# Exp and Ln from one table set, inverse roots on ScalarE, in a layer of attention and product-key experts

## The chip, the cores and the metric

The kernel runs on one core of one Trainium2 chip. The time is device microseconds of a run; the median of three runs is given. The engines are PE (TensorE), DVE (VectorE), ACT (ScalarE), POOL (GpSimd) and SP (SyncE, which only issues transfers); each works through its own instructions in order, and they wait for each other on semaphores.

## The reference

One encoder layer in float32 for 1024 prompt tokens and 8 x 16 sample tokens (9 tiles of 128 tokens in all), width 1024:

```
a = rmsnorm(h)
qd, kd, vd, qs, ks, vs = a @ w_in                      # 6 groups of 512 columns, rope on qd and kd
diff = softmax(q1 k1) v - lam * softmax(q2 k2) v       # 8 heads, rmsnorm of each head (64 wide), * 0.8
sb   = exp(log_sigmoid(z) + sum over later keys of log_sigmoid(-z)) v      # 8 heads, stick-breaking
h += concat(diff, sb) @ w_out
c = rmsnorm(h);  q = c @ w_query                       # scores against 2 x 128 keys, top 16 of the sums
h += sum over 8 heads x 16 experts of softmax(top) * gelu(c . u[idx]) * v[idx]
h += (p @ w_ple) * sigmoid(rmsnorm(h) @ w_pgate)
y = rmsnorm(h)
```

Each token takes 128 rows of expert_u and 128 of expert_v, 4 KB each, by index. Every rmsnorm is x / sqrt(mean(x^2) + eps) * gain. log_sigmoid is computed from |z|: an Abs, an Exp of the negative, a Ln of one plus that.

## The kernel before

The long axis is the stream of expert rows. A *block* e is one tile of tokens with its 128 choices; for each choice r POOL issues an indirect transfer of 128 rows of expert_u (L752) and, 16 choices behind, of expert_v (L768). Four slots hold u rows and eight hold v rows; a gather waits until its slot was used. DVE takes the dot product of each u row with the token (L2021). After each *step* of 16 choices ACT applies Gelu (`raise_products`, L1509), DVE multiplies with the gates (`weigh`, L2050), and the v rows are summed: some by DVE (`add_row`, L2035, the choices of `vector_rows`), the others by PE as a matmul with a diagonal matrix (L956). ACT makes these diagonals (`spread`, L1521) in four buffers, two choices ahead of the row that the engine has reached.

All other work is placed between the rows by hand: in each engine's program `go(n)` lets the stream advance to choice n, and then a piece of other work stands. In block e (1 to 6) the first 64 choices carry the attention of tile e + 1, 16 for each of four pairs of heads (`attending_step`): scores on PE, maximum on DVE (L2286), Exp on ACT (`softmax_top`, L1622), for stick-breaking Abs, Exp, Ln (`log_term`, L1632 to L1634), a scan on DVE (L2305 to L2312), Exp again (`raise_stick`, L1656), transposes on PE (L1016) taken by ACT (L1643), and the product with the values (L1028). The tables of ACT are loaded by instructions that the compiler places ahead of an activation whose function is not in the set loaded last. The next 64 choices, from `route_at(e, 0)` on, carry the *route* of tile e + 1: norm of the heads, w_out, norm of the tokens, w_query, top 16. Block 7 has the sample tokens' attention instead, with 80 choices. Ahead of block 0 lie the projection of the first tiles and the attention of tiles 0 and 1 without a stream; the other tiles are projected in block 0 and at the start of block 1. In block 8, the *last stage*, each step of 16 choices carries the gate, the per-layer embedding and the final norm of one finished tile f (`square_sum`, `square_out`, `norm_sum`, `norm_out` on DVE, `open_gate` with a Sigmoid on ACT, L1981); the last tile follows at the end.

Each rmsnorm has three parts. DVE sums the squares and writes the mean (L2070 for eight heads, L2093 for the tokens, L2368 for the input, L2666 in the last stage). POOL raises it to the power -1/2, between its gathers and behind a wait for the mean: `power` (L739), `power_input` (L774), `root` (L810); the places are in POOL's `go` and below it. DVE waits for the root and scales (L2076, L2098, L2374, L2683, L2701).

## Time and profile before

| | |
|---|---|
| time, median of 3 runs | 3993.82 us (3982.38 to 3994.3) |
| profiled execution, first to last instruction (its span) | 3988.5 us |
| profiled execution, its own time | not recorded apart from the span |
| PE busy | 3232.1 us, 81% |
| DVE busy | 2872.6 us, 72% |
| POOL busy | 2516.2 us, 63% |
| ACT busy | 1199.1 us, 30% |
| DMA | 1380.75 MB, mean 346 GB/s |
| longest instruction groups outside PE | u gathers on POOL 1254.2 us, dots on DVE 1297.0 us, v gathers on POOL 1222.2 us |

Busy times are sums over the instructions of an engine, and a share near 80% does not say that the engine sets the time: an engine may wait and then catch up. The DMA share is the mean busy share of the core's 16 DMA engines. The chain of waits follows the work that ended last back through what released it; "issue" in it is time in which the engine waited for nothing that the profile shows.

### The profile page before, as it was taken

The page shows a single profiled execution, that of the slowest core. Times are in us where ns is not written, and L with a number is a line of the kernel's source. Part 1 is how long each engine was busy: PE and PEld are TensorE (multiplying, and loading weights), DVE is VectorE, ACT ScalarE, POOL GpSimd, SP SyncE. Part 2 cuts the span into 40 slices and gives each one's busy share as a digit, 9 for nine tenths or more (in the row PEclk, how much of TensorE's full clock was granted, in tenths as well). Part 3 has the DMA queues.
Part 4 walks back from the last instruction along what each step waited for, and adds up shares of the span by engine and source line. Part 5 has one row for each costly group of instructions (what it writes and reads, how often), then busy time and mean ns, then how long its engine had stood idle before and what let it go on. Part 6 is the DMA issues. An engine that isn't in the chain of part 4 may idle for free.

```text
span 3988.5 us, 33505 instructions
## 1 busy us (share of the span) xinstructions
PE 3232.1 (81%) x9308; PEld 1563.7 (39%) x9308; DVE 2872.6 (72%) x5788; ACT 1199.1 (30%) x2325; POOL 2516.2 (63%) x2355
## 2 busy tenths in 40 slices
PE   7776789985978887888889778978788886868877
PEld 3443334442424433443444244434443442323333
DVE  2257988765787687769686877687768687687775
ACT  2441121242125313522452155215431342111211
POOL 0004677655677677677677767675667666567774
PEclk9988999997999999999999999989899998889998
DMA  5247999989999999999999999999999999899996
GB/s 198 90 150 270 338 368 371 380 311 398 359 383 405 370 389 378 380 363 385 364 386 362 386 354 350 358 384 340 323 363 387 365 386 409 311 361 372 390 387 224
DMA packets 456951, 1380.75 MB, mean 346 GB/s; under 512 B 49216, under 2 KB 119744, under 8 KB 455744
## 3 DMA queue, kind: packets, MB, share of 16 engines
q0 software_dynamic: 331776, 1208.11, 78.5%
q1 hardware_dynamic: 98784, 147.78, 10.5%
q10 hardware_dynamic: 26208, 22.72, 1.7%
q8 instruction: 78, 1.28, 0.1%
q14 instruction: 105, 0.86, 0.1%
HBM read 1350.11 MB, written 28.31 MB: 346 GB/s over the span
## 4 chain that ended last, share of the span: by engine, by line
PE 39%; DMA 15%; POOL 14%; DVE 13%; issue 11%; ACT 7%; SPq 1%; ACTq 0%; DVEq 0%; POOLq 0%
PE sum_ps L956 14%; POOL v_ring L768 7%; POOL u_ring L752 7%; DMA u_ring<-expert_u_in,idx_tile 7%; PE z_ps L899 6%; DMA v_ring<-expert_v_in,idx_tile 6%; PE z_ps L851 4%; DVE u_ring L2021 3%; PE z_ps L998 3%; PE sum_ps L851 2%; DVE acc L2035 2%; PE pair_ps L1028 2%; PE pair_ps L1016 2%; DMA qd<-qk_turned 1%; DVE arena L2118 1%
## 5 line engine op out<-in xcount | busy, mean ns | idle before, releaser
L956 PE MATMUL sum_ps<-v_ring,diag 128*128 128x512 f32 x3100 | 1605.6, 653 | 399.9 <-DMA v_ring<-expert_v_in,idx_tile 348.3
L752 POOL DMA_INDIRECT u_ring<-expert_u_in,idx_tile x1152 | 1254.2, 1089 | 792.3 <-DVE dots L2021 476.0
L2021 DVE CUSTOM_DVE_ANT_0 u_ring<-u_ring,z_ps 128x1024 f32<-128x1024 f32 x1072 | 1297.0, 1217 | 401.7 <-DMA u_ring<-expert_u_in,idx_tile 337.0
L768 POOL DMA_INDIRECT v_ring<-expert_v_in,idx_tile x1152 | 1222.2, 1061 | 354.2 <-issue 330.2
L956 PEld LDWEIGHTS sum_ps<-v_ring,diag 128*128 128x128 f32 x3100 | 593.8, 206 | 1163.8 <-DMA v_ring<-expert_v_in,idx_tile 584.9
L2035 DVE SCALAR_TENSOR_TENSOR acc<-v_ring,coef,acc 128x1024 f32<-128x1024 f32 x368 | 472.7, 1284 | 8.6 <-DMA v_ring<-expert_v_in,idx_tile 8.5
L1521 ACT ACTIVATE diag<-ident,coef 128x128 f32<-128x128 f32 x775 | 290.0, 397 | 620.6 <-PE sum_ps L956 565.6
L851 PE MATMUL z_ps<-weights,arena 128*128 128x512 f32 x672 | 308.2, 609 | 18.3 <-ACT arena L1533 10.1
L899 PE MATMUL z_ps<-weights,arena 128*128 128x512 f32 x672 | 298.0, 597 | 1.1 <-ACT arena L1466 1.1
L2286 DVE TENSOR_REDUCE neg_max<-z_ps 128x1 f32<-128x128 f32 (+6 forms) x112 | 89.8, 802 | 192.4 <-PE z_ps L1000 192.1
L1016 PE MATMUL pair_ps<-ident,arena 128*128 128x128 f32 x576 | 109.9, 305 | 112.6 <-ACT arena L1656 90.8
L851 PEld LDWEIGHTS z_ps<-weights,arena 128*128 128x128 f32 x672 | 130.3, 197 | 178.9 <-issue 156.7
L899 PEld LDWEIGHTS z_ps<-weights,arena 128*128 128x128 f32 x672 | 127.6, 192 | 156.7 <-issue 152.8
L1622 ACT ACTIVATE arena<-z_ps,neg_max 128x128 f32<-128x128 f32 (+6 forms) x112 | 87.2, 779 | 336.7 <-DVE neg_max L2286 336.2
L1028 PE MATMUL pair_ps<-arena 128*128 128x64 f32 x1088 | 141.1, 277 | 43.3 <-ACT arena L1643 43.3
L1028 PEld LDWEIGHTS pair_ps<-arena 128*128 128x128 f32 x1088 | 138.3, 195 | 90.6 <-issue 62.9
L739 POOL TENSOR_TENSOR rstat<-rstat,minus_half 128x8 f32<-128x8 f32 (+1 forms) x18 | 20.1, 1116 | 223.2 <-DVE rstat L2070 141.3
L998 PE MATMUL z_ps<-arena,qd 128*128 128x512 f32 (+3 forms) x352 | 140.9, 512 | 23.7 <-DMA qd<-qk_turned 11.7
L1016 PEld LDWEIGHTS pair_ps<-ident,arena 128*128 128x128 f32 x576 | 77.9, 162 | 169.0 <-ACT arena L1656 99.8
L1509 ACT ACTIVATE gelus<-dots 128x16 f32<-128x16 f32 x72 | 15.5, 215 | 409.6 <-DVE dots L2021 409.4
L1643 ACT COPY arena<-pair_ps 128x512 f32<-128x512 f32 (+3 forms) x176 | 84.9, 483 | 153.9 <-PE pair_ps L1016 151.5
L1431 PE MATMUL pair_ps<-weights 128*128 128x512 f32 x288 | 129.0, 603 | 0.7 <-ACT weights L1973 0.7
(261 smaller groups left out, 3319.2 us busy)
## 6 DMA issues: line engine op xcount, KB each, us to landing
u_ring<-expert_u_in,idx_tile POOLq DMA_INDIRECT x1152, 6.8
v_ring<-expert_v_in,idx_tile POOLq DMA_INDIRECT x1152, 6.8
weights<-w_in_in SPq DMA_DIRECT2D x6, 2048.0 KB, 18.2
u_ring<-w_query_in SPq DMA_DIRECT2D x16, 512.0 KB, 4.7
v_ring<-w_query_in SPq DMA_DIRECT2D x16, 512.0 KB, 7.7
weights<-w_out_in SPq DMA_DIRECT2D x2, 4096.0 KB, 24.1
weights<-w_query_in SPq DMA_DIRECT2D x1, 8192.0 KB, 54.3
qk_turned<-arena ACTq DMA_DIRECT2D x28, 256.0 KB, 7.4
```

The costliest lines, as they stand in the source:

```text
L752: pool.indirect_dma_start(u_rows[r % U_RING][:, :], None, ins["expert_u"], bass.IndirectOffsetOnAxis(ap=idx_tile[:, e % 2, at:at + 1], axis=0)
L768: pool.indirect_dma_start(v_rows[g % V_RING][:, :], None, ins["expert_v"], bass.IndirectOffsetOnAxis(ap=idx_tile[:, e % 2, at:at + 1], axis=0)
L851: mm = nc.tensor.matmul(bank, home.aT[:, k, :], w_in[:, k, g * W:(g + 1) * W], start=(k == 0), stop=(k == KC - 1))
L899: mm = nc.tensor.matmul(acc_ps[:, bank, :], inT[:, k, :], weights[:, k, half * W:(half + 1) * W], start=(k == 0), stop=(k == KC - 1))
L956: mm = nc.tensor.matmul(sum_ps[:, half * W:(half + 1) * W], diag[:, by_tensor[g] % DIAGS, :], v_rows[g % V_RING][:, half * W:(half + 1) * ...
L998: nc.tensor.matmul(z[:, a:a + w], q, kt.rearrange("p j k -> p (j k)")[:, a:a + w], start=True, stop=a + w < width)
L1016: mm = nc.tensor.transpose(group_ps[:, (k - a) * P:(k - a + 1) * P], src[:, k * P:(k + 1) * P], const.ident)
L1028: mm = nc.tensor.matmul(out_ps[:, 64 * h:64 * h + 64], weights_turned(i)[:, k * P:(k + 1) * P], v[:, k, 64 * (h % 2):64 * (h % 2) + 64], s ...
L1431: mm = nc.tensor.matmul(gate_ps[:, n * W:(n + 1) * W], bT[:, k, :], w_gate[:, k, n * W:(n + 1) * W], start=(k == 0), stop=(k == KC - 1))
L1521: nc.scalar.mul(diag[:, j % DIAGS, :], const.ident, coef[:, (step - 1) % 2, g % TOP:g % TOP + 1]).then_inc(diag_done, 1)
L2021: nc.vector.tensor_tensor_reduce(row, row, c, 1.0, 0.0, ALU.mult, ALU.add, dots[:, s % 2, r % TOP:r % TOP + 1]).then_inc(u_used, 1)
L2035: nc.vector.scalar_tensor_tensor(acc[:, :], row, weight, acc[:, :], ALU.mult, ALU.add).then_inc(v_added, 1)
```

## The change

The three kinds of inverse root leave POOL, whose program becomes a plain sequence of gathers. ACT computes them as Exp(-0.5 * Ln(mean)) into the same places, with a wait for the mean ahead of the Ln and one on itself between Ln and Exp. The places on ACT: choices 4 and 11 of the route, before the seventh piece of the projection (`j == 6`) for the next tile's input, after the first 16 choices for tile 2, choice 4 of each step of the last stage, and by hand in the first two tiles and at the end. DVE refines each root with one Newton step (`refine`, three small chained instructions) after its wait for it, ahead of the scaling. `load_tables` writes ACT's table loads by hand, ahead of the wait of the activation that needs them: one set for Exp and Ln, one for Gelu, one for Sigmoid, each only when another set was loaded last in program order. The constant of -1/2 goes.

```diff
@@ -57,6 +57,7 @@
 PROJECTED = ROWS + 37
 PACE = ((-ROWS, 27), (-64, 48), (THIRD_PROJECTED, 48), (PROJECTED, 2 * USES * T))
 QUARTERS = 4
+EXP_AND_LN, GELU, SIGMOID = "natural_log_exp_and_others", "gelu_and_others", "sigmoid_and_others"
 SHOWN, ROWS_UNSHOWN, WIDE = 2, (22, 44, 2, 2, 2, 2, 2, 2, 2), 4
@@ -732,13 +733,6 @@
 
         @block.gpsimd
         def _(pool):
-            def power(t, n):
-
-                width = (8, 1)[n]
-                pool.wait_ge(mean_done, 2 * t + (n + 1))
-                nc.gpsimd.tensor_tensor(stat[:, 2, 0:width], stat[:, 1, 0:width],
-                                        const.minus_half.broadcast_to((P, width)), ALU.pow).then_inc(rstd_done, 1)
-
@@ -769,61 +763,14 @@
                                         bass.IndirectOffsetOnAxis(ap=idx_tile[:, e % 2, at:at + 1], axis=0)
                                         ).then_inc(v_in[g % V_RING], 16)
 
-            def power_input(t):
-                pool.wait_ge(p_mean_done, t + 1)
-                nc.gpsimd.tensor_tensor(p_stat[:, 2:3], p_stat[:, 1:2], const.minus_half, ALU.pow).then_inc(p_rstd_done, 1)
-
-            row = [-ROWS]
-
-            def go(end):
-                for r in range(row[0], end):
-                    if r >= 0:
-                        gather_u(r)
-                    if r >= TOP:
-                        gather_v(r - TOP)
-                    if r == TOP + U_RING - 1:
-                        power_input(EARLY)
-                    for t in range(EARLY + 1, T):
-                        if halves_by(r - U_RING) // 2 <= USES * (t - 1) + 4 < halves_by(r - U_RING + 1) // 2:
-                            power_input(t)
-                row[0] = max(row[0], end)
-
             nc.gpsimd.memset(qd[:, :, :], 0.0).then_inc(cleared, 1)
             nc.gpsimd.memset(qs[:, :, :], 0.0).then_inc(cleared, 1)
-            pool.wait_ge(filled, 1)
-            power_input(0)
-            power_input(1)
-            power(0, 0)
-            power(0, 1)
-            go(SECOND_HEADS + U_RING)
-            power(1, 0)
-            go(SECOND_TOKENS + U_RING)
-            power(1, 1)
-            for e in range(1, TP):
-                go(route_at(e, 2) + U_RING)
-                power(e + 1, 0)
-                go(route_at(e, 10) + U_RING)
-                power(e + 1, 1)
-
-            def root(n, count):
-                pool.wait_ge(f_mean_done, count)
-                nc.gpsimd.tensor_tensor(fstat[:, n, 2:3], fstat[:, n, 1:2], const.minus_half, ALU.pow
-                                        ).then_inc(f_rstd_done, 1)
-
-            for f in range(TP):
-                go(ROWS * TP + TOP * f + 7)
-                root(0, squares_in(f))
-                go(ROWS * TP + TOP * f + 10)
-                if f:
-                    root(1, squares_out(f - 1))
-                go(ROWS * TP + TOP * f + TOP)
-            for g in range(ROWS * T - TOP, ROWS * T - 4):
+            for r in range(ROWS * T):
+                gather_u(r)
+                if r >= TOP:
+                    gather_v(r - TOP)
+            for g in range(ROWS * T - TOP, ROWS * T):
                 gather_v(g)
-            root(1, squares_out(TP - 1))
-            for g in range(ROWS * T - 4, ROWS * T):
-                gather_v(g)
-            root(0, squares_in(TP))
-            root(1, squares_out(TP))
 
         @block.tensor
@@ -1454,12 +1401,33 @@
         @block.scalar
         def _(act):
             at = [0]
+            table_set = [None]
+
+            def load_tables(name):
+
+                if table_set[0] != name:
+                    nc.scalar.preload_act_table_set(name)
+                    table_set[0] = name
 
             def chain(done):
 
                 at[0] += 1
                 done.then_inc(act_self_done, 1)
                 act.wait_ge(act_self_done, at[0])
+
+            def power(t, n):
+
+                mean, root = (stat[:, k, 0:(8, 1)[n]] for k in (1, 2))
+                load_tables(EXP_AND_LN)
+                act.wait_ge(mean_done, 2 * t + (n + 1))
+                chain(nc.scalar.activation(root, mean, ACT.Ln))
+                nc.scalar.activation(root, root, ACT.Exp, scale=-0.5).then_inc(rstd_done, 1)
+
+            def power_input(t):
+                load_tables(EXP_AND_LN)
+                act.wait_ge(p_mean_done, t + 1)
+                chain(nc.scalar.activation(p_stat[:, 2:3], p_stat[:, 1:2], ACT.Ln))
+                nc.scalar.activation(p_stat[:, 2:3], p_stat[:, 2:3], ACT.Exp, scale=-0.5).then_inc(p_rstd_done, 1)
 
...
@@ -1495,16 +1463,19 @@
                 nc.scalar.copy(scores_of(t, g), query_banks(t)[1]).then_inc(scores_done, 1)
 
             def exponents(count, first=0, end=HEADS):
+                load_tables(EXP_AND_LN)
                 act.wait_ge(shifted, count)
                 nc.scalar.activation(expo[:, first:end, :], expo[:, first:end, :], ACT.Exp).then_inc(raised, 1)
 
             def quarter_exponents(t, g):
+                load_tables(EXP_AND_LN)
                 act.wait_ge(shifted, QUARTERS * t + g + 1)
                 terms = gate_tile[:, t % 2, 2 * TOP * g:2 * TOP * (g + 1)]
                 nc.scalar.activation(terms, terms, ACT.Exp).then_inc(raised, 1)
 
             def raise_products(step):
 
+                load_tables(GELU)
                 act.wait_ge(u_used, step * TOP)
...
@@ -1584,6 +1555,8 @@
             def take_to(end):
                 for q in range(use_done[0], end):
                     t, j = divmod(q, USES)
+                    if j == 6 and t + 1 < T and t + 1 != EARLY:
+                        power_input(t + 1)
...
@@ -1836,6 +1815,7 @@
             def route_first():
                 go(route_at(-1, 3))
                 take_out(-1, 3)
+                power(0, 0)
                 attend_second(0, 0)
                 attend_second(0, 1)
@@ -1846,6 +1826,7 @@
                 attend_second(0, 6)
                 attend_second(0, 8)
                 attend_second(1, 0)
+                power(0, 1)
                 attend_second(1, 1)
                 take_turned(0, 1)
...
@@ -1885,8 +1866,10 @@
                 take_out(0, 3)
 
             def route_second():
+                power(1, 0)
                 take_turned(1, 0)
                 quarter_exponents(0, 0)
+                power(1, 1)
                 take_turned(1, 1)
                 quarter_exponents(0, 1)
@@ -1901,6 +1884,8 @@
                     take_query_turned(1, g)
                     take_scores(1, g)
                 quarter_exponents(0, 3)
+                go(TOP)
+                power_input(EARLY)
                 go(SECOND_CHOSEN - 2)
...
@@ -1928,8 +1914,12 @@
                 go(route_at(e, 3))
                 if e < TP - 1:
                     take_out(e, 3)
+                go(route_at(e, 4))
+                power(t, 0)
                 go(route_at(e, 6))
                 take_turned(t, 0)
+                go(route_at(e, 11))
+                power(t, 1)
                 go(route_at(e, 14))
                 take_turned(t, 1)
...
@@ -1981,20 +1972,33 @@
                     nc.scalar.activation(gate_row[:, n * W:(n + 1) * W], gate_ps[:, n * W:(n + 1) * W], ACT.Sigmoid
                                          ).then_inc(gate_taken, 1)
 
+            def root(n, count):
+                load_tables(EXP_AND_LN)
+                act.wait_ge(f_mean_done, count)
+                chain(nc.scalar.activation(fstat[:, n, 2:3], fstat[:, n, 1:2], ACT.Ln))
+                nc.scalar.activation(fstat[:, n, 2:3], fstat[:, n, 2:3], ACT.Exp, scale=-0.5).then_inc(f_rstd_done, 1)
+
             go(ROWS * TP)
             show_c(TP)
             for f in range(TP):
+                go(ROWS * TP + TOP * f + 4)
+                root(0, squares_in(f))
+                if f:
+                    root(1, squares_out(f - 1))
                 go(ROWS * TP + TOP * f + 8)
                 take_p(f)
                 go(ROWS * TP + TOP * f + 10)
                 take_b(f)
                 go(ROWS * TP + TOP * f + TOP)
                 open_gate(f)
+            root(1, squares_out(TP - 1))
             go(ROWS * T + 10)
             take_p(TP)
             go(ROWS * T + TOP)
+            root(0, squares_in(TP))
             take_b(TP)
             open_gate(TP)
+            root(1, squares_out(TP))
 
         @block.vector
...
@@ -2073,6 +2077,7 @@
             def norm_heads(t):
                 diff, work = heads_of(t)[:, 0:W], tokens_of(t)[2]
                 dve.wait_ge(rstd_done, 2 * t + 1)
+                refine(stat[:, 2, :], stat[:, 1, :], stat[:, 0, :])
...
@@ -2095,8 +2100,15 @@
 
             def norm_tokens(t):
                 dve.wait_ge(rstd_done, 2 * t + 2)
+                refine(stat[:, 2, 0:1], stat[:, 1, 0:1], stat[:, 0, 0:1])
                 nc.vector.scalar_tensor_tensor(c_row(t), mix[:, :], stat[:, 2, 0:1], tokens_of(t)[1],
                                                ALU.mult, ALU.mult).then_inc(c_done, 1)
+
+            def refine(root, mean, spare):
+
+                chain(nc.vector.tensor_tensor(spare, root, root, ALU.mult))
+                chain(nc.vector.scalar_tensor_tensor(spare, spare, -0.5, mean, ALU.mult, ALU.mult))
+                chain(nc.vector.scalar_tensor_tensor(root, spare, 1.5, root, ALU.add, ALU.mult))
 
...
@@ -2678,6 +2690,7 @@
             def norm_sum(f):
                 dve.wait_ge(rest_in, 48)
                 dve.wait_ge(f_rstd_done, squares_in(f))
+                refine(fstat[:, 0, 2:3], fstat[:, 0, 1:2], fstat[:, 0, 3:4])
```

Each further function of ACT with an Exp or a Ln gets the same `load_tables(EXP_AND_LN)` as its first line (`softmax_top`, `log_term`, `raise_stick`, `sample_softmax`, `sample_log_term`, `raise_sample_stick`), `open_gate` gets `load_tables(SIGMOID)`, and each of DVE's five scalings calls `refine` after its wait.

## Rows read from the trace of the kernel before

**Rows 1.** Busy us by engine (count), clock, DMA share, GB/s, in stretches.
```profile
157.00:303.00 146.00, 104.33 (x384) 63.26 (x385) 70.47 (x226) 58.36 (x116) 12.36 (x11) 0.86 0.48 155
371.00:760.00 389.00, 329.37 (x815) 149.46 (x816) 341.07 (x718) 67.44 (x156) 272.88 (x245) 0.93 0.94 356
1167.00:1342.00 175.00, 142.09 (x472) 74.21 (x472) 137.20 (x214) 88.14 (x158) 131.15 (x126) 0.94 1.02 406
1534.00:1722.00 188.00, 157.19 (x557) 85.81 (x556) 146.68 (x217) 98.97 (x177) 133.97 (x127) 0.91 1.00 387
1908.00:2105.00 197.00, 164.78 (x604) 93.10 (x603) 154.47 (x218) 105.97 (x177) 142.99 (x128) 0.92 0.98 375
2290.00:2504.00 214.00, 171.56 (x635) 97.08 (x635) 165.52 (x219) 111.93 (x174) 148.04 (x128) 0.92 0.94 350
2688.00:2921.00 233.00, 186.44 (x678) 105.40 (x678) 174.27 (x221) 119.09 (x174) 143.94 (x129) 0.89 0.90 329
3550.00:3926.00 376.00, 307.81 (x702) 130.56 (x701) 274.60 (x395) 64.83 (x136) 293.41 (x272) 0.93 0.99 380
```

**Rows 2.** Instruction groups of ACT: busy us, mean ns | idle us before them.
```profile
L1634 ACT ACT_TABLE_LOAD x64 | 82.1, 1283 | 1.1
L1509 ACT ACT_TABLE_LOAD x48 | 61.6, 1283 | 2.3 <-issue 1.1 <-ACT arena L1574 0.4
```

**Rows 3.** The chain of waits: start us, us, what.
```profile
8.86 1.28 ACT L1533
...
72.21 1.28 ACT L1633
...
2910.87 1.28 ACT L1656
```

**Rows 4.** Waits of PE and DVE: us in total, times, longest us.
```profile
PE pair_ps L1016 <- ACT arena L1656: 90.8, 27, 5.6
PE sum_ps L956 <- ACT diag L1521: 50.6, 31, 6.6
...
DVE arena L2305 <- ACT arena L1634: 64.9, 25, 6.0
```

**Rows 5.** Instruction groups of POOL: three of the four powers.
```profile
L739 POOL TENSOR_TENSOR rstat<-rstat,minus_half 128x8 f32<-128x8 f32 x9 | 15.0, 1670 | 141.4 <-DVE rstat L2070 141.3
L810 POOL TENSOR_TENSOR fstat<-fstat,minus_half 128x1 f32<-128x1 f32 x18 | 12.7, 706 | 37.1 <-DVE fstat L2666 36.7
...
L739 POOL TENSOR_TENSOR rstat<-rstat,minus_half 128x1 f32<-128x1 f32 x9 | 5.0, 561 | 81.9 <-DVE rstat L2093 81.9
```

**Rows 6.** Timeline of ACT: start us, us, instruction.
```profile
68.07 0.31 ACT L1633 ACTIVATE arena<-arena 128x128 f32<-128x128 f32 x1
...
69.69 0.40 ACT L1634 ACTIVATE arena<-arena,one 128x128 f32<-128x128 f32 x1
```

**Rows 7.** Timeline of POOL; in brackets idle us before it.
```profile
412.43 0.68 POOL L774 TENSOR_TENSOR p_stat<-p_stat,minus_half 128x1 f32<-128x1 f32 x1 [5.37 <-DVE p_stat L2368]
...
749.84 1.47 POOL L774 TENSOR_TENSOR p_stat<-p_stat,minus_half 128x1 f32<-128x1 f32 x1 [4.79 <-DVE p_stat L2368]
```

**Rows 8.** A short stretch during the first of these waits, as rows 1.
```profile
410.00:414.00 4.00, 4.00 (x11) 1.75 (x10) 3.86 (x12) 0.00 (x0) 1.38 (x2) 1.00 0.05 20
```

**Rows 9.** Timeline of DVE, the end of an input's mean.
```profile
550.80 0.15 DVE L2367 TENSOR_SCALAR p_stat<-p_stat 128x1 f32<-128x1 f32 x1
550.99 0.16 DVE L2368 SCALAR_TENSOR_TENSOR p_stat<-p_stat 128x1 f32<-128x1 f32 x1
```

**Rows 10.** Timelines of DVE, PE and ACT in the last stage.
```profile
3752.36 0.15 DVE L2666 TENSOR_SCALAR fstat<-fstat 128x1 f32<-128x1 f32 x1
...
3756.75 1.99 PE L956 MATMUL sum_ps<-v_ring,diag 128*128 128x512 f32 x4 [1.60 <-DMA v_ring<-expert_v_in,idx_tile]
...
3928.39 1.27 ACT L1521 ACTIVATE diag<-ident,coef 128x128 f32<-128x128 f32 x4
...
3936.59 0.15 DVE L2666 TENSOR_SCALAR fstat<-fstat 128x1 f32<-128x1 f32 x1
```

12 lines of the change are left out of this document (10 added, 2 removed).

## The prediction

> **What bounds the kernel now.** I read first the stretches of the span, cut at the ends of the blocks of 128 expert rows: the share of the DMA engines and their rate, beside the busy times [rows 1]. From 371 us on the DMA share is 0.90 to 1.02 and no engine is busy all the time: the stream of expert rows sets the pace, but not everywhere equally. Length times rate gives what the attention parts of the blocks move: block 3 188 x 387 = 72.8 MB, block 4 73.9, block 5 74.9, block 6 76.7 MB. At the 406 GB/s of block 2 that would take 179, 182, 184 and 189 us; it takes 188, 197, 214 and 233. So 9, 15, 30 and 44 us are not the DMA's. Before 303 us the DMA share is 0.48 and PE is busy 104 of 146 us: a chain of dependent steps decides there.
>
> Second, the groups of ScalarE's instructions: 241 table loads in 13 groups, the two largest of 64 and 48 [rows 2]; L1633 and L1656 have 32 each, L1622 24. At 1283 ns each they are 309 us of ScalarE's 1199.
>
> Third, whether they cost anything outside ScalarE. The chain of waits, asked for in windows, has loads of 1.28 us as links of their own: between 370 and 2930 us 52 of the lines L1633, L1634 and L1656 (1 in block 1, 3 in block 2, 12 in each of blocks 3 to 6, which is 3 for each pair of heads). In 60 to 303 us there are 9, and 9 more stand there as "issue" pieces of 1.18 to 1.26 us just ahead of a Ln; one is at 8.86 us. The first two and the last are [rows 3]. The waits agree: PE waited 90.8 us in 27 places for the Exp of L1656, VectorE 64.9 us in 25 places for the Ln of L1634 [rows 4].
>
> Last GpSimd: 45 powers, 38.8 us busy in four groups [rows 5], queued between the gathers, so that a wait for a mean stops the gathers behind it.
>
> **Table loads.** With one set for Exp and Ln the switches inside an attention step go; a load to Gelu and one back stay for each step of 16 rows that has an exponent. In ScalarE's program order that is 1 at the start, 15 in block 0, 12 in each of blocks 1 to 6 (six of eight steps have an exponent, one of the six only because of the inverse roots), 14 in block 7, 3 per tile in the last stage (24, before 16) and 3 at the end: 129. So 112 fewer, 144 us less ScalarE; 90 small activations of 0.22 us come in, +20. Neither is a gain by itself; what counts is where the loads stood.
>
> A switch costs on the path: the Exp ends at 68.07 + 0.31 = 68.38, the Ln starts at 69.69 [rows 6], so 1.31 us. The Trainium skill, "ScalarE: Activation LUTs", section "What ACT_TABLE_LOAD costs", adds a drain of about 1.38 us to each load of 1283 ns, some 2.66 us per switch. By that rule each link would give back twice as much. No such gap stands in the row, so the sum takes 1.28.
>
> Attention of blocks 3 to 6: 12 x 1.28 = 15.4 us of links per block. Blocks 5 and 6 are 30 and 44 us above the DMA's pace, so nearly all comes back (14 and 15); block 4 has 15, I take 8; block 3 has 9, I take 4; block 2, with 3 links at a share of 1.02, 1. Sum 42. Low bound 15 (half, and in blocks 5 and 6 alone); high 80 (all 51 links, 65, and 15 of the fourth switch of each pair of heads, which runs beside the chain). Blocks 1 and 7, where few loads are links: 3, from 0 to 10.
>
> Start: 19 links, 24.4 us. From 60 to 157 us they are 6, 7.5 us, beside PE's projection: I take 5. From 157 to 303 us 12, 15 us: 13. The one at 8.86: 1. Sum 19, from 8 to 24.
>
> **GpSimd freed.** The six roots of the input norm between 410 and 750 us stand where GpSimd could issue its next gather, as its slot is free, but waits for the mean: 5.4, 5.3, 5.9, 2.9, 4.1 and 4.8 us, with the powers 33 us; the first and the last are [rows 7]. These waits starve the DMA: its share from 410 to 414 us is 0.05 [rows 8]. Next late there is VectorE, busy 341 of 389 us, or PE with 329 [rows 1]; so I take 15, from 0 to 33. The wide roots of the route (1.67 us, 7 in the stream [rows 5]) save at most 12, and the gather behind them mostly waits for VectorE's next dot as well: 4. The narrow ones save nothing for that reason. In the last stage 16 powers of 0.7 us [rows 5] stand between gathers, 11 at most; at a DMA share of 0.99 [rows 1] I take 4.
>
> **Newton step.** 45 times three chained instructions on VectorE. Nearest rows: two chained small ones of the input norm, 0.15 us long, 0.19 apart [rows 9]. So 0.5 us each, 23 in all. In the stream most of it lies in VectorE's waits for expert rows; on the path are the norms of heads and tokens ahead of PE's transposes, the start and the tail. Against it go VectorE's waits for GpSimd's root in the last stage. I take +5, from -5 to +23.
>
> **New waits on ScalarE.** Ln and Exp stand behind a wait for VectorE's mean, and behind them in the queue wait the diagonals with which PE sums expert rows. ScalarE is up to four diagonals ahead of PE. In a tile of the last stage it would stand until the second mean, at 3752.5, and PE uses the next diagonal at 3756.75 [rows 10]: nothing is lost, and the routes are alike. At the end it is otherwise: the root of tile 7 stands ahead of all diagonals of the last step; its mean is ready at 3936.7, and now the diagonals start at 3928.39 [rows 10]. So they start 8.3 us later, PE's rows with them, and the last eight gathers wait for PE to free their slots. I take +8, from 0 to +9. The two roots after the last sum cost 0.4 us each more than GpSimd's: +1.
>
> **Sum.** -42 - 3 - 19 - 15 - 4 - 4 + 5 + 8 + 1 = -73. From the profiled span of 3988.5 us this gives 3915.5. What lies around the span is not shown; the median of the three runs, 3993.8, is 5.3 above it, so 3921. The likeliest case's own range is 3882 to 3957.
>
> **Rivals.** (a) The DMA swallows the attention's gain: a shorter chain is answered by slower transfers. For it: shares of 0.98 and 1.00 in blocks 4 and 3. Against it: 350 and 329 GB/s in blocks 5 and 6, where 406 has been reached. What stays is the start, a third of the 45 and half of the 23: -19 - 15 - 12 + 14 = -32, 3962. (b) Slower: diagonals are late not only at the end but at all 22 places in the stream where ScalarE now waits for a mean (8 tiles, 14 in the routes). At half the tail's 8.3 us each, 92 us stand against 87 gained; with the Newton steps' 5 and 8 more at the tail +18, 4012. It decides from 3.3 us per place on, (87 - 14) / 22. For it: PE waited 50.6 us for diagonals before [rows 4]. Against it: the lead of four. (c) The change does not do what it says: the stream's gain goes to the DMA, and late diagonals and Newton steps eat the start's: 3994. (d) A switch holds ScalarE twice as long as its load is, so that the 71 links give back 60 us more: 3861. Against it is the 1.31 us [rows 6]. This is the page's drain.
>
> **How the numbers follow.** Forecast 0.66, (a) 0.19, (b) 0.06, (c) 0.06, (d) 0.03. Less than 0.3% (12 us) can't be told from no change. The forecast and (d) lie beyond it, of (a) 0.15; so faster 0.84, same 0.10, slower 0.06. The range goes from 3872, toward (d), over (a) to the edge of no change, 3982.
>
> **What would show it.** Table loads 129, none left at L1633, L1634 and L1656 but those right after a Gelu; ScalarE busy near 1075 us. PE's wait for L1656 and VectorE's for L1634 down to a third. The attention of blocks 5 and 6 200 and 218 us long, that of block 3 within 5 us of before. No hole in the DMA after an input norm. In the tail diagonals that start only after the last tile's mean. The forecast is wrong if blocks 5 and 6 keep their length, or if PE's wait for diagonals grows by tens of us.

## The result, and the profile after

The changed kernel took 3964.54 us (median of 6 runs, 3961.95 to 3968.24), the kernel before 3994.06 (6 runs, 3978.02 to 3996.76): ratio 0.9935, 95% interval 0.9918 to 0.9953. It is 0.65% faster, 29.5 us. 73 us were forecast; the time lies inside the range, near its upper end, and outside the likeliest case's own 3882 to 3957.

The profiled execution has a span of 3959.8 us. These are lines of its page: busy times, the chain by engine, and two instruction groups (busy us, mean ns | idle us before them).

```profile
PE 3216.9 (81%) x9308; PEld 1552.2 (39%) x9308; DVE 2894.4 (73%) x5922; ACT 1072.6 (27%) x2303; POOL 2459.2 (62%) x2310
...
PE 32%; DMA 23%; DVE 17%; POOL 12%; issue 11%; ACT 3%; SPq 1%; ACTq 0%; DVEq 0%; POOLq 0%
...
L903 PE MATMUL sum_ps<-v_ring,diag 128*128 128x512 f32 x3100 | 1598.1, 649 | 468.6 <-DMA v_ring<-expert_v_in,idx_tile 416.2
...
L1409 ACT ACT_TABLE_LOAD x129 | 165.5, 1283 | 6.9 <-ACT arena L1545 2.3
```

The lines of the page before that answer to the second and the third of them:

```profile
PE 39%; DMA 15%; POOL 14%; DVE 13%; issue 11%; ACT 7%; SPq 1%; ACTq 0%; DVEq 0%; POOLq 0%
...
L956 PE MATMUL sum_ps<-v_ring,diag 128*128 128x512 f32 x3100 | 1605.6, 653 | 399.9 <-DMA v_ring<-expert_v_in,idx_tile 348.3
```

129 loads and 1072.6 us of ScalarE are as forecast (129, near 1075), beside the groups of 64 and 48 in [rows 2]. The chain lost ScalarE (7% before, 3% now) and gained DMA (15% before, 23% now). PE's waits for a row of expert_v grew from 348.3 to 416.2 us, by 68 us, while its waits for ScalarE's Exp, below, fell by 54.

The waits that answer to [rows 4] (us in total, times, longest us):

```profile
PE sum_ps L903 <- ACT diag L1492: 51.0, 32, 7.1
PE pair_ps L963 <- ACT arena L1632: 36.5, 34, 3.3
...
DVE arena L2317 <- ACT arena L1609: 29.3, 17, 4.7
```

L1632 is the Exp that was L1656 (90.8 us before), L1609 the Ln that was L1634 (64.9 before): down to 0.40 and 0.45, where a third was forecast. PE's wait for diagonals, 51.0, is where it was (50.6), which removes rival (b).

Where the time went is read by stage. The 72 Gelu activations, one for each 16 rows, mark the same places in every kernel, so their starts cut the span into comparable pieces. Differences to the kernel before, in us, each from one profiled execution:

| | forecast | changed kernel | tables alone | constant kept |
|---|---|---|---|---|
| start, no stream | -19 | -14.0 | -17.0 | -12.4 |
| block 0, projection | -15 | +0.2 | +2.1 | -0.9 |
| attention, blocks 2 to 6 | -42 | -30.0 | -34.1 | -43.6 |
| routes, blocks 2 to 6 | -4 | +21.3 | +14.5 | +21.4 |
| blocks 1 and 7 | -3 | +4.8 | -5.6 | -4.2 |
| last stage | -4 | -17.1 | -0.5 | -19.2 |
| tail | +9 | +6.1 | 0.0 | +8.0 |
| Newton steps | +5 | in the above | - | in the above |
| span | -73 | -28.7 | -40.6 | -50.9 |

These sums scatter. Four of the kernels below have the constant kept and differ in their tail and in unused bytes alone; over them the start reads -10.3 to -15.2, block 0 -0.6 to -5.7, the attention -39.1 to -43.6, the routes +9.1 to +21.4 and the last stage -14.7 to -19.2.

The last two columns are experiments below. The forecast's attention, tail and counts came out; three pieces did not: the projection gave nothing, the routes became longer, and the last stage gave four times its term. And the changed kernel is slower than the same kernel with one unused constant.

Stretches of the changed kernel, as [rows 1]: the projection, the attention of blocks 2 and 6, the last stage.

```profile
357.00:716.00 359.00, 302.52 (x746) 135.54 (x747) 319.71 (x693) 72.04 (x161) 257.54 (x225) 0.94 0.97 360
...
1153.00:1334.00 181.00, 150.30 (x474) 78.48 (x474) 138.28 (x216) 68.59 (x144) 130.70 (x128) 0.90 1.02 396
...
2680.00:2896.00 216.00, 182.26 (x689) 103.75 (x688) 172.30 (x219) 99.20 (x159) 142.21 (x128) 0.94 0.95 352
...
3533.00:3891.00 358.00, 300.08 (x696) 129.43 (x696) 280.23 (x437) 81.12 (x173) 271.59 (x257) 0.93 1.01 399
```

Block 6 is 17 us shorter at 352 GB/s instead of 329. Block 2, whose DMA was busy before as now (1.02), moves 396 GB/s where it moved 406: the same bytes in 6 us more. That second difference turned out below to be no matter of tables or roots.

### The profile page after: what moved, and what is told of

Same layout as the page of the kernel before. It is cut to its first block, busy times and chain, and to the rows that moved or that the text cites. A ratio compares the mean times of both kernels' runs of the same rounds, so it can differ in the third digit from the quotient of the medians.

```text
span 3959.8 us, 33577 instructions
## 1 busy us (share of the span) xinstructions
PE 3216.9 (81%) x9308; PEld 1552.2 (39%) x9308; DVE 2894.4 (73%) x5922; ACT 1072.6 (27%) x2303; POOL 2459.2 (62%) x2310
## 3 DMA queue, kind: packets, MB, share of 16 engines
q1 hardware_dynamic: 98784, 147.78, 10.7%
## 4 chain that ended last, share of the span: by engine, by line
PE 32%; DMA 23%; DVE 17%; POOL 12%; issue 11%; ACT 3%; SPq 1%; ACTq 0%; DVEq 0%; POOLq 0%
DMA u_ring<-expert_u_in,idx_tile 14%; PE sum_ps L903 11%; DMA v_ring<-expert_v_in,idx_tile 8%; POOL u_ring L746 6%; POOL v_ring L762 6%; PE z_ps L846 5%; DVE u_ring L2025 4%; PE z_ps L798 3%; DVE acc L2039 2%; PE sum_ps L798 2%; PE z_ps L945 2%; PE pair_ps L975 1%; DVE arena L2321 1%; DVE arena L2130 1%; DMA qd<-qk_turned 1%
## 5 line engine op out<-in xcount | busy, mean ns | idle before, releaser
L903 PE MATMUL sum_ps<-v_ring,diag 128*128 128x512 f32 x3100 | 1598.1, 649 | 468.6 <-DMA v_ring<-expert_v_in,idx_tile 416.2
L746 POOL DMA_INDIRECT u_ring<-expert_u_in,idx_tile x1152 | 1292.6, 1122 | 1094.2 <-DVE dots L2025 609.8
L2025 DVE CUSTOM_DVE_ANT_0 u_ring<-u_ring,z_ps 128x1024 f32<-128x1024 f32 x1072 | 1297.7, 1217 | 430.2 <-DMA u_ring<-expert_u_in,idx_tile 355.8
L762 POOL DMA_INDIRECT v_ring<-expert_v_in,idx_tile x1152 | 1165.7, 1012 | 362.5 <-issue 326.0
L903 PEld LDWEIGHTS sum_ps<-v_ring,diag 128*128 128x128 f32 x3100 | 583.3, 203 | 1232.0 <-DMA v_ring<-expert_v_in,idx_tile 668.4
L2025 DVE CUSTOM_DVE_ANT_0 u_ring<-u_ring,c_rows 128x1024 f32<-128x1024 f32 x80 | 96.9, 1221 | 28.4 <-DMA u_ring<-expert_u_in,idx_tile 28.2
```

The source lines that it names most:

```text
L746: pool.indirect_dma_start(u_rows[r % U_RING][:, :], None, ins["expert_u"], bass.IndirectOffsetOnAxis(ap=idx_tile[:, e % 2, at:at + 1], axis=0)
L762: pool.indirect_dma_start(v_rows[g % V_RING][:, :], None, ins["expert_v"], bass.IndirectOffsetOnAxis(ap=idx_tile[:, e % 2, at:at + 1], axis=0)
L903: mm = nc.tensor.matmul(sum_ps[:, half * W:(half + 1) * W], diag[:, by_tensor[g] % DIAGS, :], v_rows[g % V_RING][:, half * W:(half + 1) * ...
L2025: nc.vector.tensor_tensor_reduce(row, row, c, 1.0, 0.0, ALU.mult, ALU.add, dots[:, s % 2, r % TOP:r % TOP + 1]).then_inc(u_used, 1)
```

## Experiments

Each kernel was timed in five rounds beside the kernel before; ratios are to that.

**Tables alone, and roots alone.** `tables_only` is the kernel before with `load_tables` and nothing else; `switches_back` is the changed kernel whose Exp and Ln use two sets again.

```diff
# tables_only: before.py with
+                load_tables(EXP_AND_LN)   # exponents, softmax_top, log_term, raise_stick, sample_*
+                load_tables(GELU)         # raise_products
+                load_tables(SIGMOID)      # open_gate
# switches_back: after.py with
             def log_term(i, s, n):
...
+                load_tables(EXP_ONLY)
                 chain(nc.scalar.activation(u, u, ACT.Exp, scale=-1.0))
+                load_tables(EXP_AND_LN)
```

> The kernel before with the hand-placed table loads alone; the inverse roots stay on GpSimd. The changed kernel is 29 us faster in its profile: by its parts start -14, attention of blocks 5 and 6 -31, last stage -17, but the first step of the routes of blocks 3 and 4 and other routes +22, tail +6. Theory S (the stream swallows it: a shorter chain in the attention empties the rings, and the DMA burst at the start of a route then shows): the routes get longer here too, by 15 to 22 us, the last stage keeps its 376 us, no tail hole; total -20 to -30 against before. Theory W (the new waits on ScalarE and the Newton steps lengthen the routes): routes as before, total -50 to -60.

> The changed kernel with the switches between Exp and Ln put back where they were in the attention (one set for Exp, another for Ln), the roots on ScalarE and the Newton steps kept. Theory S: routes as before the change (184 us), attention of blocks 5 and 6 back to 214 and 233, last stage -17 and tail +6 kept: total -5 to -15 against before. Theory W: the routes keep their +22, total +5 to +15.

Measured: `tables_only` 3946.02 us, ratio 0.9888 (0.987 to 0.9906), 42 us less than before, which lies between the ranges of theories S and W. It is faster than the full change. `switches_back` took 4020.3, ratio 1.0081 (1.0064 to 1.0098), 32 us more than before and outside both ranges. It has 284 loads, 43 more than the kernel before, so it does not put the old loads back one for one and is no clean counterpart. So the tables are worth 42 us (3988.4 before in that comparison), and everything else together costs 18. The question turned round: not where the tables' gain went, but what in the roots costs time.

**Newton steps, and the tail.** `no_newton` returns from `refine` at once. `tail_fixed` puts the last tile's root behind the eighth choice of its step.

```diff
# no_newton
             def refine(root, mean, spare):
+                return
# tail_fixed
-            root(1, squares_out(TP - 1))
+            go(ROWS * T + 8)
+            root(1, squares_out(TP - 1))
             go(ROWS * T + 10)
```

> The changed kernel without the Newton steps (the roots are left as Ln and Exp give them), 135 small VectorE instructions fewer. Theory S: 0 to 5 us faster than the changed kernel. Theory W with the Newton steps as its cause: 15 to 23 us faster than the changed kernel.

> The changed kernel with the last tile's root moved behind the first five diagonals of the last step. The tail after the last Gelu takes 68.7 us in the changed kernel, 62.6 before. If the queue behind that root is the cause, 6 to 8 us come back; if not, 0.

Measured: 3962.95 us, ratio 0.9933 (0.9917 to 0.995), without the Newton steps, no different from the changed kernel's 0.9935: 45 steps cost nothing that can be told. With the mended tail 3956.24, ratio 0.9927 (0.9899 to 0.9954); the runs scatter (to 3987.97) and don't tell it from the changed kernel, but its tail is 0.9 us over before instead of 6.1. The timeline of ScalarE in the changed kernel's tail (start us, us; in brackets idle us before it) shows the wait:

```profile
3893.76 1.28 ACT L1409 ACT_TABLE_LOAD   x1
3901.43 0.20 ACT L1978 ACTIVATE fstat<-fstat 128x1 f32<-128x1 f32 x1 [6.39 <-DVE fstat L2678]
3901.67 0.20 ACT L1979 ACTIVATE fstat<-fstat 128x1 f32<-128x1 f32 x1
3901.78 1.26 ACT L1492 ACTIVATE diag<-ident,coef 128x128 f32<-128x128 f32 x4
```

ScalarE is idle for 6.39 us ahead of the Ln, and the four diagonals come right behind the Exp. In [rows 10] they came 8.3 us ahead of that mean.

**Which roots cost it.** Both kernels are `tables_only` with a part of the roots moved: those of the routes, or those of the last stage (with the mended tail).

```diff
# tables_and_route: POOL's power(t, n) goes to ACT as in the change; power_input and root stay
# tables_and_last:  POOL's root(n, count) goes to ACT as in the change; power and power_input stay
```

> The table loads by hand and the two roots of each route (heads, tokens) on ScalarE with Newton steps; the roots of the projection's input and of the last stage stay on GpSimd. The changed kernel is 18 us slower than the tables alone though its last stage is 17 us shorter, so 35 us are lost elsewhere. Theory W (ScalarE waits for a mean in the middle of its route work, diagonals and other pieces behind it come late): most of the 35 us are here, 3966 to 3981 us, the routes of blocks 2 to 6 longer than with the tables alone by 10 us or more together. Rival I (the input roots lost it, in ScalarE's pieces of the projection, start to block 1): 3943 to 3951 us.

> The table loads by hand, GpSimd's roots kept everywhere but in the last stage, which has them on ScalarE with the Newton steps, the last tile's root behind the eighth choice of its step. Theory 1 (the last stage's gain comes from GpSimd no longer waiting for means between gathers and is independent of the tables): the last stage 11 to 17 us shorter than with the tables alone (3946.0), the rest as with the tables alone, so 3930 to 3935 us. Rival (the last stage was shorter in the changed kernel only since it began with fuller or emptier buffers after 64 choices of free gathering in block 7): last stage within 5 us of before, 3943 to 3948 us.

Measured: with the routes' roots 3952.95, ratio 0.9904 (0.9883 to 0.9924), below what theory W asked for and 2 us above rival I's range; with the last stage's 3928.26, ratio 0.9858 (0.9831 to 0.9885). The routes' roots cost nothing that can be told from the tables alone (0.9888), so the waits of ScalarE for means were the wrong suspect. The last stage gained its 17.5 us undiminished, as theory 1 said. That left the projection's roots, but the stage tables spoke against them: all kernels built on the changed one had blocks 1 to 7 0 to 4 us off before (`switches_back` 25 above it), those built on the kernel before 25 to 29 us below it, and in most of these blocks there is no projection. What the two families differ in everywhere is the constant of -1/2, which the change deletes. In this program's layout each one-element constant takes 32 bytes of a partition, and all buffers follow it. As I add up the buffers, the rings begin before at byte 116480 and 132864, multiples of 256, and in the changed kernel 32 lower; no trace shows an address, and what the runs below vary is the distance from that place.

**The place of the buffers.**

```diff
# after_aligned: after.py;  before_shifted: before.py (before_64: two of them, before_224: seven)
     c.lam = ctx.enter_context(nc.sbuf_tensor("lam", [P, 1], F32))[:, :]
+    c.pad = ctx.enter_context(nc.sbuf_tensor("pad", [P, 1], F32))[:, :]
# rings_aligned: after_aligned with
         v_ring = sb("v_ring", [P, V_RING, D])
+        sb("pad_behind_rings", [P, 1])
```

> The changed kernel with one unused constant of four bytes for each partition kept where the constant of -1/2 stood. Each constant takes 32 bytes of a partition, so without it all buffers behind it start 32 bytes earlier: the rings of expert rows at an address that is 32 more than a multiple of 64, where before they began at a multiple of 64. With that constant all buffers lie as before; the instructions are those of the changed kernel. Theory A (the place of the buffers costs the changed kernel the 27 us by which blocks 1 to 7 of it, of the kernel with the switches back, of the one without Newton steps and of the one with the mended tail lie above the same blocks of all kernels with the tables alone): 3935 to 3942 us, and the DMA engines' busy time falls by 15 to 35 us from 3148 us on the gathers' queue. Theory I (ScalarE's roots of the projection's input, or the roots together, cost it): 3960 to 3968 us, no change.

> The kernel before with one unused constant more, so that all buffers behind the constants start 32 bytes later, off the multiples of 64; the instructions are the same. Theory A: 15 to 35 us slower than before, near 4015 us. Theory I: no change.

> The changed kernel with the kept constant and 32 unused bytes more behind the rings: the weights and the two rings of expert rows lie as before, all buffers behind them (token rows, sum, diagonals, the attention's arena) as in the changed kernel modulo 64. Theory A1 (it is the transfers into the rings, 1208 of 1381 MB, that are slower off a multiple of 64): as with the kept constant alone, 3935 to 3942 us. Theory A2 (it is the engines' reads and writes of the other buffers): near 3964 us. Theory I: 3960 to 3968 us as well, then told apart by the kept constant alone.

> The changed kernel with the kept constant and with the last tile's root on ScalarE behind the eighth choice of the last step. Theory A, with the tail's wait at 5 to 6 us as measured: 3929 to 3936 us, level with the kernel that has the tables and the last stage's roots alone (3928.3). Theory I: near 3956 us, as with the mended tail alone.

Measured: `after_aligned` 3931.59 us, ratio 0.9862 (0.9841 to 0.9882), 33 us below the changed kernel by the medians and 29 by the ratios, with no instruction changed. `before_shifted` 4009.19, ratio 1.0048 (1.003 to 1.0067), 19 us slower. `rings_aligned` 3927.07, ratio 0.9847 (0.9827 to 0.9867): with weights and rings alone at their old place the loss is gone. `aligned_tail_fixed` took 3923.71, ratio 0.9845 (0.9824 to 0.9865). The three medians with the constant kept lie 3 to 8 us below their ranges. Theory A holds, and A1 in it, except that no run tells the rings from the weights ahead of them; theory I falls.

The DMA issues show it (median us from issue to landing at the end; the rows of expert_v are within 0.1 of those of expert_u in each). The kernel before:

```profile
u_ring<-expert_u_in,idx_tile POOLq DMA_INDIRECT x1152, 6.8
```

The same shifted by 32 bytes:

```profile
u_ring<-expert_u_in,idx_tile POOLq DMA_INDIRECT x1152, 7.4
```

The changed kernel:

```profile
u_ring<-expert_u_in,idx_tile POOLq DMA_INDIRECT x1152, 7.8
```

The changed kernel with the kept constant:

```profile
u_ring<-expert_u_in,idx_tile POOLq DMA_INDIRECT x1152, 7.1
```

The gathers' queue is busy longer too: share times span is 0.785 x 3988.5 = 3131 us before and 3162 when shifted; 3148 in the changed kernel and 3122 with the kept constant. The engines, on the other hand, read the shifted rings as fast as before: one dot of VectorE takes 1217 ns either way, one matmul of PE on a row of expert_v 653 and 655 ns. So it is the transfers that got slower. How that becomes time is less plain than I took it to be, as the light rows below show. The stretch of block 2's attention in `after_aligned` and then in `before_shifted`, to be read beside [rows 1] (175 us, 406 GB/s):

```profile
1150.00:1325.00 175.00, 144.89 (x474) 75.49 (x472) 137.32 (x214) 68.17 (x142) 131.08 (x126) 0.94 1.02 405
```

```profile
1172.00:1350.00 178.00, 147.80 (x472) 76.04 (x472) 137.44 (x214) 88.16 (x158) 130.52 (x126) 0.91 1.02 399
```

**Which boundary, and is it the arena too?** Until here I took it for a boundary of 64 bytes. Two more shifts of the kernel before, and one kernel with 32 bytes ahead of the arena (kept constant, mended tail), which put the arena at a multiple of 256 for the first time.

> The kernel before with two unused constants more, which put the rings of expert rows (at multiples of 256 bytes before, at 32 more in before_shifted) at 64 bytes more than a multiple of 256; the instructions are the same. The Trainium skill, DMA: Bandwidth & Descriptors, section How a descriptor splits into AXI transactions, lets a transfer start at the 256-byte boundary below its address, so that a start off the boundary costs one transaction more. Theory B256 (the boundary that counts is 256 bytes, as in that section): slower than before as before_shifted, by 10 to 25 us. Theory B64 (a multiple of 64 is enough, as I put it until now): no change, within 6 us.

> The kernel before with seven unused constants more: the rings start at 224 bytes more than a multiple of 256, as in the changed kernel. Theory B256 with unused bytes (what is fetched below the start costs as well, 32 bytes in before_shifted, 224 here): 25 to 35 us slower than before, the loss of the changed kernel against itself with the kept constant. Theory B256 without them (only the split costs): 15 to 20 us slower, as before_shifted. Theory B64 (off a multiple of 64 by 32, as in both): the same 15 to 20 us.

> The changed kernel with the kept constant, the mended tail, and 32 unused bytes ahead of the attention's arena, so that the arena too begins at a multiple of 64 (before and after_aligned it begins 32 behind one). Theory A1 (only the transfers into the rings gain from the multiple of 64): 3920 to 3928 us, level with the kept constant and the mended tail (3923.7). Rival A2 (the arena's transfers and accesses gain too): 3905 to 3918 us.

Measured: 64 bytes off 4015.8 us, ratio 1.0046 (1.0029 to 1.0064); 224 bytes off 4015.97, ratio 1.0053 (1.0032 to 1.0074). With 32 bytes off (1.0048) the three are the same: a multiple of 64 is not enough, and the distance made no difference here. Of the expectations, B64 falls by the 64 bytes; the 22 us at 224 bytes lie between the two versions of B256. A shift of 128 bytes was not run, so these runs do not tell whether the boundary is 128 or 256 bytes. The Trainium skill, "DMA: Bandwidth & Descriptors", section "How a descriptor splits into AXI transactions", says that a transfer which does not start on a 256-byte boundary begins with a transaction from the boundary below. These runs agree in that every start off the boundary cost time (19 to 22 us), though they show no single transaction. The same section says that the bytes in front are fetched and cost beats as well, one for a start 32 bytes off and seven for one 224 off; the runs don't show that, with 1.0048 and 1.0053. The section speaks of what is read, and that it holds for the side that is written, as here, is my reading. Whether the changed kernel really loses more by it (29 to 33 us, 0.73% by the ratios) than the kernel before (19 to 22 us, 0.46 to 0.53%) is not settled; with their intervals the two overlap. `all_aligned` took 3923.7, ratio 0.984 (0.9817 to 0.9863), level with `aligned_tail_fixed`: the arena's place is worth nothing that can be told. These two are the fastest here of the kernels that compute everything.

**What the rows' stream takes from the tables' gain.** `light_before` and `light_tables` gather a quarter of each row of expert_v (from the ninth on), which takes the DMA share from 0.9 to 1.0 down to 0.7 to 0.85. `small_before` and `small_tables` cut the megabyte that is reloaded at the start of each route to 16 KB.

```diff
# light_*
+                n = D if g < V_RING else D // 4
-                pool.indirect_dma_start(v_rows[g % V_RING][:, :], None, ins["expert_v"],
+                pool.indirect_dma_start(v_rows[g % V_RING][:, 0:n], None,
+                                        bass.AP(ins["expert_v"].tensor, 0, [[n, 16384 * D // n], [1, n]]),
# small_*: load_tokens(i)
+                n = 16 if i > 2 else D
-                sp.dma_start(tokens_of(i)[0], ins["x_all"][i * P:(i + 1) * P, :]).then_inc(x_in, 16)
+                sp.dma_start(tokens_of(i)[0][:, 0:n], ins["x_all"][i * P:(i + 1) * P, 0:n]).then_inc(x_in, 16)
...
```

> The kernel before with each gathered row of expert_v a quarter as long (1 KB for each token instead of 4 KB) from the ninth on, all instructions the same; what it computes from these rows is left wrong. It serves as the base of the next run. Theory S (the stream of rows through the DMA engines, share 0.94, sets the length of the blocks whenever the other chains leave room): the share falls to about 0.6 and the blocks to what DVE, PE and the attention's chain set: DVE is busy 2873 us, so 3400 to 3750 us. Rival (the engines' chains set the blocks, DMA is only busy alongside): 3900 us or more.

> The same light rows of expert_v with the table loads by hand as in the run with the tables alone (48 us fewer than before in loads of the attention blocks 2 to 6 and more at the start, roots on GpSimd). Theory S (with full rows the stream swallows what blocks 2 to 4 and the routes should have gained, 44 us of an expected 73 left): without it the attention blocks 2 to 6 are 10 us shorter each and the routes are not longer, in all 65 to 85 us below the run with light rows and the loads of before. Rival N (the loads of blocks 2 to 4 were never on a path, whatever the rows): the difference stays 35 to 50 us, with blocks 2 to 4 unchanged.

> The kernel before with the reload of a tile's rows and of their gain at the start of each route, from tile 3 on, cut to 16 of 1024 columns (16 KB instead of 1 MB; what later work makes of the rest is left wrong). Base of the next run. Theory R (before, the rings are full when the attention's chain ends, and the first step of the route is run off them while this megabyte lands): 0 to 8 us faster than before, the first route steps of blocks 3 to 5 within 2 us of before (45 to 48 us). Rival: the megabyte costs its own time in every route whatever the rings hold: 2 to 3 us in each of six, 12 to 18 us faster.

> The same cut of the reload with the table loads by hand, roots on GpSimd. With the tables alone the first step of the route is 5 to 8 us longer than before in blocks 4 to 6 (45.1 to 52.8 us in block 5), and PE waits 8.3 us there for a row of expert_v. Theory R (the rings are empty at the end of the shorter attention, and the megabyte that lands then holds up the rows): the first route steps fall by 4 to 6 us in each of blocks 3 to 6, 15 to 30 us below the tables alone (3946.0), more than the same cut brings before. Rival G (the step is longer since the rings must be filled again, with the reload or without it): the steps stay over 50 us, and the cut brings what it brings before.

Measured: `light_before` 3928.46 us, ratio 0.984 (0.9824 to 0.9856), which is what the rival said and not theory S (3400 to 3750): a third less to transfer (931 MB instead of 1381) shortens the kernel by 1.6% only, so most of its length is held by the engines' chains. That holds even where the DMA share was 1.02. The attention of block 2 in `light_before`, to be read beside [rows 1]:

```profile
1148.00:1323.00 175.00, 148.17 (x477) 76.88 (x476) 137.42 (x216) 88.18 (x159) 135.32 (x129) 0.91 0.84 265
```

It takes the same 175 us with 46 MB as with 71, so it is not the rate of the transfers that sets its length, and the prediction had used its 406 GB/s as the DMA's pace. With the rings off their place this attention is 2.6 to 4.8 us longer (three shifts of the kernel before); by which path slower transfers lengthen it stays open. `light_tables` 3858.91, ratio 0.9671 (0.9654 to 0.9689): the tables are worth 69.6 us there against 42 with full rows, within what theory S gave. By stage, `light_tables` less `light_before`: start -20.9, attention of blocks 2 to 6 -60.6 (-4.3, -1.7, -12.6, -20.0, -22.0), their routes +19.4. So nearly the full price of the 51 links, 65 us, was there to be had; with full rows the attention gave 34 to 44, and the rest went with the transfers. But blocks 2 and 3 gained little even with light rows, and the routes grew as much as with full ones. That part of theory S fell.

The growth sits in one place, the first 16 choices of the routes of blocks 3 to 6 (in block 2 the same step was 54.9 us before and 49.4 with the tables alone). Their lengths:

| first 16 choices, us | block 3 | block 4 | block 5 | block 6 |
|---|---|---|---|---|
| before | 48.1 | 46.4 | 45.1 | 48.7 |
| tables alone | 52.3 | 51.6 | 52.8 | 53.4 |
| light rows, loads as before | 45.7 | 46.4 | 44.5 | 47.9 |
| light rows, tables | 50.6 | 51.2 | 51.0 | 47.1 |
| no reload, loads as before | 48.4 | 45.3 | 44.9 | 49.1 |
| no reload, tables | 53.3 | 49.0 | 49.1 | 52.2 |

In block 5 of `tables_only` PE stands still in it (timeline of PE):

```profile
2475.84 3.65 PE L957 MATMUL sum_ps<-v_ring,diag 128*128 128x512 f32 x8
2487.74 3.78 PE L957 MATMUL sum_ps<-v_ring,diag 128*128 128x512 f32 x4 [8.25 <-DMA v_ring<-expert_v_in,idx_tile]
```

At the same place before, the waits of PE hold no row of expert_v at all. The reload's share is not told from none: `small_before` 3990.29, ratio 1.0005 (0.9987 to 1.0022), `small_tables` 3939.51, ratio 0.9877 (0.9852 to 0.9901) against 0.9888 with the reload. The four steps sum to 188.3 before, 210.1 with the tables and 203.6 with the tables and no reload. Those 6.5 us can't be called the reload's: the same sum is 203.0 in `tables_and_route`, which has it. So theory R falls. What makes the growth of some 22 us is argued, not shown: before, the attention ended on ScalarE's chain with all rings full, and the first step of the route was run off them.

## Why the forecast was right or wrong, step by step

73 us were forecast and 29.5 came. Two terms of the sum failed against it: the input roots (-15, +0.2 measured) and the routes (-4, +21.3 measured, of which +14.5 come with the tables alone). The largest piece, 29 to 33 us, is one that the sum had at nothing without a reason, since it never asked where the buffers lie. The last stage was mis-sized the other way (-4, -17 measured). The result is 2.5 us from rival (a)'s 3962, and that is chance: (a) had a third of the attention's gain kept and half of that of the input roots, routes and last stage, where 30 of 45 us of attention were kept, nothing from the input roots, and 17 from the last stage.

- **Table loads, count and price.** Right: 129 loads. `switches_back`, where the loads are written by hand, has a switch on a chain of two activations (timeline of ScalarE):

```profile
68.30 0.31 ACT L1608 ACTIVATE arena<-arena 128x128 f32<-128x128 f32 x1
68.63 1.28 ACT L1409 ACT_TABLE_LOAD   x1
69.93 0.40 ACT L1610 ACTIVATE arena<-arena,one 128x128 f32<-128x128 f32 x1
```

  From the end of the Exp at 68.61 to the Ln it is 1.32 us, as the 1.31 from [rows 6]; in the changed kernel the Ln starts at 69.60, 0.03 us behind the Exp's end. Rival (d), the drain, is out.
- **Attention, -42.** The mechanism and the size were right: -34.1 to -43.6 in the seven kernels with the tables, full rows and reload, and the rings in their place. The changed kernel has -30.0, and the two others that share its rings and its tables (`no_newton`, `tail_fixed`) -24.2 and -30.2. The split by blocks rested on 406 GB/s as the DMA's pace, which the light rows refute, so that part of the agreement is luck. The attention of block 5 is 200.9 us and of block 6 215.3 (forecast 200 and 218), that of block 3 187.7 (187.8 before).
- **Start, -19.** -14.0; -17.0 with the tables alone. Inside its bounds.
- **Input roots, -15.** Failed; +0.2. The mechanism was half right. The hole behind the first mean is mostly filled: the DMA share is 0.65 in the four microseconds around it, where [rows 8] has 0.05. But GpSimd's waits only changed their name. From 357 to 716 us they read

```profile
POOL u_ring L746 <- DVE dots L2025: 59.8, 51, 11.6
```

  where from 371 to 729 us before they read

```profile
POOL u_ring L752 <- DVE dots L2021: 27.5, 22, 10.2
...
POOL p_stat L774 <- DVE p_stat L2368: 23.5, 5, 5.9
```

  51.0 us together. VectorE, busy 320 of 359 us, frees the slots no sooner. "Next late there is VectorE" stood in the prediction, and the term should have been near 0, its low bound: block 0 is -6.3 to +0.2 in the eight kernels with these roots on ScalarE and -2.2 to +2.5 in the three that have the tables by hand, full rows and reload, and the roots on GpSimd. No run moves these roots alone.
- **Route, -4.** Failed; +21.3. I priced the roots and not what the shorter attention leaves behind for the next stage. `tables_only`, with GpSimd's roots, has +14.5, and `tables_and_route`, +13.8, shows that the moved roots add nothing. The three shifts of the kernel before add 5 to 7 us in the routes, which would make up the rest. Rival (a) named the give-back but put it on the DMA; with a third less to transfer it is as large.
- **Last stage, -4.** Failed in size; -17.1. I took the DMA share of 0.99 as a bound. The groups of GpSimd in that stretch (3550 to 3926 us, before) show what the bound was:

```profile
L768 POOL DMA_INDIRECT v_ring<-expert_v_in,idx_tile x131 | 142.8, 1090 | 42.5 <-issue 39.8 <-PE sum_ps L956 2.7
L752 POOL DMA_INDIRECT u_ring<-expert_u_in,idx_tile x126 | 140.5, 1115 | 39.7 <-issue 33.9 <-DVE dots L2021 5.8
L810 POOL TENSOR_TENSOR fstat<-fstat,minus_half 128x1 f32<-128x1 f32 x15 | 10.7, 713 | 0.4
```

  Busy 294.0, idle 82.6, of which only 8.5 is a wait for another engine and 73.7 GpSimd's own issue: it hardly waited for another engine in 376 us, so an instruction taken from it can shorten the stage. The same stretch of the changed kernel:

```profile
L746 POOL DMA_INDIRECT u_ring<-expert_u_in,idx_tile x126 | 146.3, 1161 | 46.3 <-issue 30.5 <-DVE dots L2025 15.8
L762 POOL DMA_INDIRECT v_ring<-expert_v_in,idx_tile x131 | 125.9, 961 | 39.9 <-issue 38.1 <-PE sum_ps L903 1.8
```

  The 10.7 us of roots are gone, the gathers of v are 16.9 us shorter and those of u 5.8 longer, and now it waits 15.8 for dots. The rate rose from 380 to 399 GB/s at a share of 1.01. Why a gather of v takes 961 ns instead of 1090 is not shown. Nor does a run separate from this VectorE's waits for GpSimd's root, 12.0 us in 7 places before, which went too; `tables_and_last` shows only that the moved roots bring the whole 17.5.
- **Newton steps, +5.** Within the bounds, at 0 in the runs (0.9933 against 0.9935).
- **New waits on ScalarE, +8, and the last two roots, +1.** Right: tail +6.1, +8.0 with the rings in place, and back to before with the root behind the eighth choice. Elsewhere nothing, as said: PE's wait for diagonals 51.0. Rival (c), no change, is out by the interval.
- **What had no step.** The diff deletes a constant, and the rings of rows move off a multiple of 256. By `after_aligned` against the changed kernel this costs 29 to 33 us, the largest part of the 43.5 by which the forecast missed. The prediction counted every instruction and never asked where the buffers would lie. With the constant kept the kernel takes 3931.6 against the forecast 3921. There the other misses remain: routes +25, projection +14, start +7, last stage -15, Newton -5, with the small ones 22 us between the profiled executions (-50.9 for -73) and 14 between the medians (-58.8 for -73). Single terms of this list move by some 10 us from one such kernel to the next, as said at the table.

## What to carry to other kernels

Look at the layout as at the instructions: a deleted scalar can shift every buffer behind it, and this kernel paid 19 to 33 us for gathers to places off a multiple of 256 bytes; when a change is compared, hold the addresses, or compare both placements. A DMA share near 1 is no proof that the DMA is the bound: take bytes away and see whether the stretch gets shorter, and ask whether the engine that issues ever rests. When a stage gets shorter, price the stage behind it, which may have lived off buffers that the slow one filled.

## What was not expected of the hardware

- Rows of 4 KB gathered to places 32, 64 or 224 bytes off a multiple of 256: the kernel takes 0.46 to 0.53% longer (19 to 22 us of some 3990), and the median landing rises from 6.8 to between 7.3 and 7.5 us, whatever the distance. 128 bytes off was not run.
- A third less to transfer (931 MB instead of 1381) brings 1.6%, though the DMA share was 0.9 or above in nearly all of the stream; the attention of block 2, at a share of 1.02, went from 175.1 to 174.5 us.
- A change that removes all waits of the gathering engine for a mean leaves its total of waits no smaller, 51.0 us before and 59.8 after, in a stage where the consumer sets the pace.
